# Attention scores as row-tiled products of 64 rows instead of a block diagonal of keys

## The edit

The rows of queries and keys are put in another order, so that rows 0 to 63 belong to the first group of keys and rows 64 to 127 to the second. Keys are kept once (`Kt`, no zeros), and each pair of heads takes two products of 64 rows and 256 columns, which write to two PSUM banks, instead of one of 128 rows and 512 columns. The order of heads in `P` and in the values step follows. The rotated rows of the keys now lie in two places, so the rotation on GpSimd runs over all 128 partitions, with tables that hold 1 and 0 in the rows that aren't rotated (written once), and the exchange of rows takes four small transfers instead of two. ScalarE copies the keys once instead of twice.

```diff
-    tk = sbuf(a1, "tk", [32, 2, 512], F32)
+    tk = sbuf(a1, "tk", [128, 2, 512], F32)
+    XP = sbuf(a1, "XP", [128, 512], F32)
...
-    Kbd = sbuf(a1, "Kbd", [128, 2, 5, 2, 128], BF16)
-    XP = sbuf(a1, "XP", [32, 512], F32)
+    Kt = sbuf(a1, "Kt", [128, 2, 5, 128], BF16)
...
             for g, lo in enumerate((0, 16)):
-                src = table_rows(lo, 8, 128 + 512 * i, 512)
-                e.dma_start(out=tq[:, g, :], in_=custom_ap(src, [[0, 16], [TL, 8], [1, 512]])).then_inc(
-                    *sig["tq%d" % g].inc(i))
+                src = custom_ap(table_rows(lo, 8, 128 + 512 * i, 512), [[TL, 8], [0, 8], [1, 512]])
+                for kv in range(2):
+                    e.dma_start(out=tq[64 * kv:64 * kv + 64, g, :], in_=src).then_inc(*sig["tq%d" % g].inc((i, kv)))
...
-            src = custom_ap(table_rows(0, 8, t0, n), [[0, 4], [TL, 8], [1, n]])
-            e.dma_start(out=tk[:, 0, 0:n], in_=src).then_inc(*sig["tk0"].inc(i))
-            for x in range(2):
-                src = custom_ap(table_rows(8 + 8 * x, 8, t0, n), [[0, 2], [TL, 8], [1, n]])
-                e.dma_start(out=tk[16 * x:16 * x + 16, 1, 0:n], in_=src).then_inc(*sig["tk1"].inc((i, x)))
+            for g, rows, reps in ((0, table_rows(0, 8, t0, n), 2), (1, table_rows(8, 16, t0, n), 1)):
+                src = custom_ap(rows, [[0, reps], [TL, 16 // reps], [1, n]])
+                for kv in range(2):
+                    e.dma_start(out=tk[64 * kv:64 * kv + 16, g, 0:n], in_=src).then_inc(*sig["tk%d" % g].inc((i, kv)))
...
-                for x in range(2):
-                    e.dma_start(out=XP[16 * x:16 * x + 16, 0:n], in_=Kc[16 - 16 * x:32 - 16 * x, 0:n]).then_inc(
-                        *sig["xk%d" % x].inc(i))
+                for x in range(4):
+                    lo = 64 * (x // 2)
+                    e.dma_start(out=XP[lo + 8 * (x % 2):lo + 8 * (x % 2) + 8, 0:n],
+                                in_=Kc[lo + 8 - 8 * (x % 2):lo + 16 - 8 * (x % 2), 0:n]).then_inc(*sig["xk%d" % x].inc(i))
...
-                    dst = custom_ap(q_d[i % 2, 16 * p], [[512, 8], [4096, 16], [1, 512]])
+                    dst = custom_ap(q_d[i % 2, 8 * p], [[64 * 4096, 2], [512, 64], [1, 512]])
...
                 for c2 in range(2):
-                    r = e.matmul(out=ps[:, b + c2, :], lhsT=qT[:, t % 2, 2 * j + c2, 128 * st:128 * st + 128],
-                                 rhs=Kbd[:, t % 2, st:st + 2, :, :].rearrange("p a b t -> p (a b t)"), start=True, stop=True)
+                    for kv in range(2):
+                        half = slice(64 * kv, 64 * kv + 64)
+                        r = e.matmul(out=ps[:, b + kv, 256 * c2:256 * c2 + 256],
+                                     lhsT=qT[half, t % 2, 2 * j + c2, 128 * st:128 * st + 128],
+                                     rhs=Kt[half, t % 2, st:st + 2, :].rearrange("p a t -> p (a t)"), start=True, stop=True)
...
-                for kv in range(2):
-                    dst = Kbd[:, 0, 0:1, kv, :] if i < 0 else Kbd[:, i % 2, 1:5, kv, :]
-                    act(dst, Kc[:, 0:128 * nb].rearrange("p (b t) -> p b t", b=nb), AF.Copy, scale=col(C_KV + kv)).then_inc(
-                        *sig["kad"].inc(i if kv else (i, "half")))
+                dst = Kt[:, 0, 0:1, :] if i < 0 else Kt[:, i % 2, 1:5, :]
+                e.copy(out=dst, in_=Kc[:, 0:128 * nb].rearrange("p (b t) -> p b t", b=nb)).then_inc(*sig["kad"].inc(i))
...
-                        r = act(P[:, i % 2, j // 2, hh, :], ps[:, b + c2, 128 * kv:128 * kv + 128], AF.Exp, scale=0.125,
-                                bias=nm[:, i % 2, 4 * j + 2 * c2 + kv:4 * j + 2 * c2 + kv + 1])
+                for kv in range(2):
+                    for c2 in range(2):
+                        hh = 4 * (j % 2) + 2 * kv + c2
+                        r = act(P[:, i % 2, j // 2, hh, :], ps[:, b + kv, 256 * c2:256 * c2 + 128], AF.Exp, scale=0.125,
+                                bias=nm[:, i % 2, 4 * j + 2 * kv + c2:4 * j + 2 * kv + c2 + 1])
...
-                    pair = ps[:, b:b + 2, :].rearrange("p c (a k t) -> p c a k t", a=2, k=2)
-                    old, new = pair[:, :, 0, :, :], pair[:, :, 1, :, :]
+                    pair = ps[:, b:b + 2, :].rearrange("p k (c a t) -> p k c a t", c=2, a=2)
+                    old, new = pair[:, :, :, 0, :], pair[:, :, :, 1, :]
...
-                tt(attn[:, m % 2, 256 * y:256 * y + 256].rearrange("p (h d) -> p h d", h=4), pv[:, :, 0:64],
-                   sm.unsqueeze(2).to_broadcast([128, 4, 64]), ALU.mult).then_inc(*sig["nrm"].inc(val))
+                tt(attn[:, m % 2, 256 * y:256 * y + 256].rearrange("p (c k d) -> p k c d", c=2, k=2),
+                   ps[:, bank_of[("pv",) + val], :].rearrange("p (k c d) -> p k c d", k=2, c=2)[:, :, :, 0:64],
+                   sm.rearrange("p (k c) -> p k c", k=2).unsqueeze(3).to_broadcast([128, 2, 2, 64]),
+                   ALU.mult).then_inc(*sig["nrm"].inc(val))
...
+                if (i, b) == last_unit:
+                    e.wait_ge(*mm.of(("z",) + last_unit))
+                    e.memset(tk[:, 0, :], 1.0).then_inc(*sig["tkz"].inc(0))
+                    e.memset(tk[:, 1, :], 0.0).then_inc(*sig["tkz"].inc(1))
+                    e.memset(XP[:], 0.0).then_inc(*sig["tkz"].inc(2))
...
-                for x in range(2):
+                e.wait_ge(*sig["tk0"].of((i, 1)))
+                for x in range(4):
                     e.wait_ge(*sig["xk%d" % x].of(i))
-                kr = Kc[0:32, 0:n]
+                kr = Kc[:, 0:n]
...
-                e.tensor_copy(out=Kbd[:, (i + 1) % 2, 0, :, :], in_=Kbd[:, i % 2, 4, :, :]).then_inc(*sig["kcy"].inc((i, 0)))
+                e.tensor_copy(out=Kt[:, (i + 1) % 2, 0, :], in_=Kt[:, i % 2, 4, :]).then_inc(*sig["kcy"].inc((i, 0)))
```

More of the change, by code:

```diff
@@ L51 @@
 C_MHALF = 67
-C_KV = 68
-NCST = 70
+NCST = 68
 R_BOUT = 0
@@ L95 @@
     "gz", "resid", "init1", "neg", "cmb", "mx", "nm", "den", "rcp", "nrm", "gate", "finV", "rt", "vd",
-    "idf", "mtri", "rs0", "rs", "uhead", "utail", "wtail", "chead", "ctail", "bmul", "ka", "kb", "kr", "kcy", "qad",
+    "idf", "mtri", "tkz", "rs0", "rs", "uhead", "utail", "wtail", "chead", "ctail", "bmul", "ka", "kb", "kr", "kcy", "qad",
     "dm", "pu", "pl", "fin",
@@ L104 @@
     + ["qd%d" % i for i in range(8)] + ["qr%d" % i for i in range(3)]
-    + ["xk%d" % i for i in range(2)] + ["pT%d" % i for i in range(2)]
+    + ["xk%d" % i for i in range(4)] + ["pT%d" % i for i in range(2)]
 )
@@ L377, in write_program @@
     tq = sbuf(a1, "tq", [128, 2, 512], F32)
-    tk = sbuf(a1, "tk", [32, 2, 512], F32)
+    tk = sbuf(a1, "tk", [128, 2, 512], F32)
+    XP = sbuf(a1, "XP", [128, 512], F32)
+    vec = sbuf(a1, "vect", [128, NVEC], F32)
     rt = sbuf(a1, "rt", [128, 4, 512], F32)
@@ L381, in write_program @@
     Kc = sbuf(a1, "Kc", [128, 512], F32)
-    vec = sbuf(a1, "vect", [128, NVEC], F32)
-    Kbd = sbuf(a1, "Kbd", [128, 2, 5, 2, 128], BF16)
-    XP = sbuf(a1, "XP", [32, 512], F32)
+    Kt = sbuf(a1, "Kt", [128, 2, 5, 128], BF16)
     vaug = sbuf(a1, "vaug", [128, 2, 5, 2, 65], BF16)
@@ L541, in _ @@
                     e.wait_ge(*sig["tb%d" % g].of(0))
+                e.wait_ge(*sig["tkz"].of(2))
                 tables_k(-1)
@@ L805, in _ @@
                     for kv in range(2):
-                        hh = 4 * (j % 2) + 2 * c2 + kv
-                        o = 128 * (2 * c2 + kv)
+                        hh = 4 * (j % 2) + 2 * kv + c2
+                        o = 128 * (2 * kv + c2)
                         e.matmul(out=ps[:, b, o:o + 65], lhsT=PU[:, u, hh, :], rhs=vaug[:, t % 2, st, kv, :], start=True,
@@ L945, in _ @@
                 b = bank_of[("sc", i, j)]
-                for c2 in range(2):
-                    for kv in range(2):
-                        hh = 4 * (j % 2) + 2 * c2 + kv
-                        r = act(P[:, i % 2, j // 2, hh, :], ps[:, b + c2, 128 * kv:128 * kv + 128], AF.Exp, scale=0.125,
-                                bias=nm[:, i % 2, 4 * j + 2 * c2 + kv:4 * j + 2 * c2 + kv + 1])
+                for kv in range(2):
+                    for c2 in range(2):
+                        hh = 4 * (j % 2) + 2 * kv + c2
+                        r = act(P[:, i % 2, j // 2, hh, :], ps[:, b + kv, 256 * c2:256 * c2 + 128], AF.Exp, scale=0.125,
+                                bias=nm[:, i % 2, 4 * j + 2 * kv + c2:4 * j + 2 * kv + c2 + 1])
                 r.then_inc(*sig["pexp"].inc((i, j)))
@@ L1123, in _ @@
                     for g in range(2):
-                        e.wait_ge(*sig["tq%d" % g].of(i))
+                        e.wait_ge(*sig["tq%d" % g].of((i, 1)))
                     if i:
@@ L1173, in _ @@
                     e.wait_ge(*sig["cmb"].of((i, j)))
-                    mx = ps[:, b, 256:260]
+                    mx = ps[:, b, 128:132]
                     e.tensor_reduce(out=mx, in_=old, axis=AX.X, op=ALU.max).then_inc(*sig["mx"].inc((i, j)))
@@ L1325, in _ @@
                 e.wait_ge(*sig["kcp"].of(i))
```

(14 more changed lines are left out.)

## The computation

```python
def odd_mixer(y, cos, sin, w_in, b_in, sinks, w_out, b_out):
    proj = y @ w_in + b_in
    q, k, v, z = jnp.split(proj, ...)          # 1024, 128, 128, 1024 columns
    q = partial_rotary(q.reshape(b, s, 16, 64), cos, sin)
    k = partial_rotary(k.reshape(b, s, 2, 64), cos, sin)
    attn = sliding_window_gqa_sinks(q, k, v.reshape(b, s, 2, 64), sinks)
    return (attn * jax.nn.silu(z)) @ w_out + b_out

def sliding_window_gqa_sinks(q, k, v, sinks):
    # blocks of 128 queries; kb, vb: the block before and the block itself
    scores = jnp.einsum("bnqkgd,bnskd->bnkgqs", qb, kb) * 64 ** -0.5
    scores = jnp.where(band, scores, -jnp.inf)  # 128 keys for each query
    m = jnp.maximum(jnp.max(scores, -1), sink)
    p = jnp.exp(scores - m)
    p = p / (jnp.sum(p, -1) + jnp.exp(sink - m))
    return jnp.einsum("bnkgqs,bnskd->bnqkgd", p, vb)
```

## Baseline

| | |
|---|---|
| median of 3 runs | 1545.3 us (1539.01 to 1545.6) |
| the profiled execution | 1540.57 us, span of its slowest core 1539.0 us |
| TensorE busy | 1428.0 us, 93% of the span |
| VectorE, ScalarE, GpSimd busy | 856.7, 703.0, 565.1 us |
| chain that ended last, by engine | PE 75%, issue 6%, DVE 6%, DMA 5%, ACT 4%, POOL 3% |
| the score products, L790 | 217 records of 256, 70.3 us, 393 ns each |

### Its profile

The page is one execution under the profiler, slowest core; times in us unless marked ns, Lnnn a source line. Parts: engine busy times, 40 slices in busy tenths (PEclk is TensorE's granted clock), DMA queues, the critical chain, the costliest instruction groups (busy, mean ns, idle before and its releaser), DMA issues.

```text
span 1539.0 us, 29713 instructions; the slowest of 8 cores (1524.0 to 1539.0 us)
## 1 busy us (share of the span) xinstructions
PE 1428.0 (93%) x8324; PEld 718.5 (47%) x8400; DVE 856.7 (56%) x1597; ACT 703.0 (46%) x1398; POOL 565.1 (37%) x943
## 2 busy tenths in 40 slices
PE   3999999999999999999999999879787999999884
PEld 2454444444444445646555444434434455455442
DVE  3355554653653653545555445247555777776774
ACT  4243442442443343424334323256554777677762
POOL 2421231231331331413223231144636566566454
PEclk9999999999999999999999999899998999999987
DMA  9994432441542432634242382368697676776532
GB/s 179 169 185 83 124 48 49 131 56 49 130 56 55 124 42 58 140 58 103 49 124 39 86 142 81 119 195 164 138 150 155 171 175 163 190 177 150 158 96 83
DMA packets 161576, 178.63 MB, mean 116 GB/s; under 512 B 115480, under 2 KB 125432, under 8 KB 157704
## 3 DMA queue, kind: packets, MB, share of 16 engines
q1 hardware_dynamic: 152776, 134.90, 33.7%
q0 software_dynamic: 8208, 41.42, 17.8%
q10 hardware_dynamic: 432, 0.41, 0.1%
HBM read 122.27 MB, written 67.78 MB: 123 GB/s over the span
## 4 chain that ended last, share of the span: by engine, by line
PE 75%; issue 6%; DVE 6%; DMA 5%; ACT 4%; POOL 3%; SPq 2%; DVEq 0%; ACTq 0%; POOLq 0%
PE ps L646 39%; PE ps L726 14%; PE ps L742 11%; PE ps L824 5%; PE ps L790 2%; DMA PF<-P 2%; ACT P L831 1%; DMA XP<-Kc 1%; PE ps L653 1%; ACT L831 1%; DVE SW L1069 1%; DMA qd<-qs 1%; PE ps L808 1%; PE ps L810 1%; SPq L613 1%
## 5 line engine op out<-in xcount | busy, mean ns | idle before, releaser
L646 PE MATMUL ps<-yT,we 128*128 128x512 bf16 (+1 forms) x3456 | 690.9, 362 | 0.0
L646 PEld LDWEIGHTS ps<-yT,we 128*128 128x128 bf16 x3456 | 337.2, 98 | 343.8 <-issue 2.8
L742 PE MATMUL ps<-yL,w 128*128 128x512 bf16 (+1 forms) x1096 | 253.4, 383 | 1.7 <-DVE y1s L971 1.5
L726 PE MATMUL ps<-wo,big 128*128 128x512 bf16 x1032 | 227.4, 379 | 6.4 <-DVE big L971 3.5
L831 ACT ACTIVATE P<-ps,nm 128x128 bf16<-128x128 f32 x512 | 144.6, 371 | 77.0 <-DVE nm L974 76.8
L971 DVE TENSOR_TENSOR h<-ps,h 128x512 f32<-128x512 f32 x130 | 89.2, 686 | 149.7 <-PE ps L726 136.6
L1304 POOL TENSOR_TENSOR big<-SW,SZ 128x512 bf16<-128x512 f32 (+1 forms) x72 | 94.8, 1317 | 208.5 <-DVE SW L971 208.5
L726 PEld LDWEIGHTS ps<-wo,big 128*128 128x128 bf16 x1056 | 103.0, 98 | 128.3 <-issue 7.4
L742 PEld LDWEIGHTS ps<-yL,w 128*128 128x128 bf16 x1096 | 104.4, 99 | 119.8 <-issue 9.6
L1069 DVE TENSOR_TENSOR_SCAN SW<-SU,wcar 128x512 f32<-128x512 f32 (+1 forms) x72 | 86.4, 1200 | 113.5 <-POOL SU L1287 94.4
L974 DVE SCALAR_TENSOR_TENSOR SZ<-SU,cstt,SZ 128x512 f32<-128x512 f32 (+1 forms) x144 | 101.8, 707 | 78.0 <-ACT SZ L831 66.1
(11 more groups left out here) (108 smaller groups left out, 1569.2 us busy)
## 6 DMA issues: line engine op xcount, KB each, us to landing
h<-x_ext SPq DMA_DIRECT2D x33, 512.0 KB, 5.5
h1d<-h SPq DMA_DIRECT2D x32, 512.0 KB, 2.9
h1d<-rowc POOLq DMA_DIRECT2D x32, 512.0 KB, 8.0
h<-h1d SPq DMA_DIRECT2D x32, 512.0 KB, 5.4
out<-h SPq DMA_DIRECT2D x32, 512.0 KB, 3.4
y1d<-y1s SPq DMA_DIRECT2D x33, 256.0 KB, 2.2
yL<-y1d SPq DMA_DIRECT2D x33, 256.0 KB, 5.3
we<-wB POOLq DMA_DIRECT2D x8, 1024.0 KB, 15.7
```

Of the source, the lines that this page charges most:

```text
L646: r = e.matmul(out=ps[:, b, 0:n], lhsT=wk[:, kc, :], rhs=src(kc), start=kc == 0, stop=kc == 7)
L726: r = e.matmul(out=ps[:, bk, :], lhsT=big[:, kc, 128 * st:128 * st + 128], rhs=wo[:, kc, 512 * nh:512 * nh + 512], start=o == 0, stop=o == 15)
L742: r = e.matmul(out=ps[:, b, 0:n], lhsT=wk[:, kc, :], rhs=src(kc), start=kc == 0, stop=kc == 7)
```

## Forecast, written ahead of the run

The prediction took TensorE to set most of the pace in the second layer. Of 18 us won on the path, 9 us went to changes of row grouping; 1545 less 9 gave 1536 us, range 1517 to 1559.

## Measured

Run time went up by 4.6%.

The kernel became slower: the ratio to the kernel before is 1.0464, 95% interval 1.0434 to 1.0495, so about 72 us of 1545. The profiled execution took 1616.1 us, its slowest core 1614.6 us.

The account below looks back on a forecast made before the run.

Parts of the forecast that it names:

- TensorE sets most of the pace in the second layer, so two thirds of what it saves counts: Second layer: chain of waits about 60% on TensorE's matmuls, 7.7% on score products; 18 us of the saving on the path.
- 27.5 us of products go, and a third of a full drain comes back for each change of row grouping: Score products: 27.5 of 55 us go, 18 on the path; 256 row changes cost 9 us, a third of 28.
- the extra table loads and exchange transfers may give back 1 us: SyncE's queue: two more table loads and two more exchange loads per tile, some 0.6 us apiece, giving back 1 us or so.
- a full drain for each change makes it slower, 1555 us: Score products: full emptying and a bared weight load lose 28 us against 18 won; slower by over 0.5% had chance 0.30.
- the rotation over 128 partitions: Key rotation on GpSimd: 128 partitions instead of 32 with the same columns, so the same time.
- the single copy of the keys: ScalarE: one copy of the keys instead of two saves 0.7 us for each of eight tiles, mostly off the path.
- the strided reads: VectorE and ScalarE reading PSUM: as many elements as before; a strided read changes little.

## Afterwards

### Why the prediction was wrong

The forecast was a gain of 9 us (1536 us, range 1517 to 1559). The kernel after took 1616 us, 4.64% more than before.

**The main cause, which the forecast did not have.** The change also rewrote the destination of the store that brings each tile's queries to memory: from an outermost dimension of 8 to one of 2. This store alone, put into the kernel before, took it to between 1603.23 and 1608.7 us, ratio 1.0382 (1.0320 to 1.0445); with the old destination put back alone, the kernel after took 1557.27 us, ratio 1.0064 (1.0028 to 1.0099). With the same bytes at the same new places, but each store cut into its two halves, the kernel after took 1559.21 us, ratio 1.0095. With the new shape a share of 0.14 of the 16 DMA engines is busy while it moves, two engines at 48 GB/s, where it was 0.54 at 191 GB/s. The step of the forecast that failed is this: it had no term for the store and doesn't name it, though the change rewrites its destination. The bytes and the runs of 1 KB are the same as before; the number of engines is not.

**How two engines hold up the whole kernel.** All but nine of layer 1's loads and stores are issued from one queue, in order. At the start of the layer four query stores held it for 9.44 us instead of 2.66, so the exchange of rotary rows and all that follows came late: the first scores started at 1026.07 us instead of 1010.69. After that a store seldom holds the queue by its issue (median 0.54 us, 0.62 before). The queue then stands still where it waits for a tile's stores to land before it reads them back: 58.0 us in layer 1 in the kernel after and 58.6 us in the kernel before with the new store, against 20.9 to 33.1 us in the kernel before and the four other kernels. At the end of one such wait, from 1091 to 1093 us, the share of busy DMA engines was 0.15, again two of 16. The transposes of the probabilities stand behind these waits: from issue to landing they took 5.5 us in the median after and 4.2 before. In layer 1 GpSimd waited 156.7 us for them after and 101.8 before:

```profile
POOL PU L1377 <- DMA PF<-P: 156.7, 30, 13.8
```

```profile
POOL PU L1369 <- DMA PF<-P: 101.8, 25, 11.4
```

(Total us, times, longest; first the kernel after.) How much of the loss comes by which of these waits wasn't separated. And after TensorE has waited, its granted clock is lower, so it works off what it has more slowly. In the kernel after it waited for a load of queries until 1101 us; the granted clock from 1101.7 to 1104 us was 0.53, about the lower level of 1.2 GHz, and from 1106 to 1113 us 1.00, which is 2.4 GHz. In the chain of waits eight products of 512 columns hold it for 2.97 us there, and some microseconds later for 1.73.

```profile
1102.84 2.97 PE ps L827 x8
...
1111.07 1.73 PE ps L742 x8
```

**The step: TensorE sets most of the pace in the second layer, so two thirds of what it saves counts.** True of the kernel before as a reading, but not a reason to look at TensorE alone. The chain there already had the transposes and the exchange at 10% together, in single pieces of up to 11.5 us; after the change the transposes alone hold 16.8% of it and the products of the projections 14.8%, where they held 5.8 and 32.7%.

**The step: 27.5 us of products go, and a third of a full drain comes back for each change of row grouping.** The mechanism was right, the price was off. The products of two row halves do overlap, but going over to 64 rows costs a gap of 0.09 us, and the group of four then takes 0.33 us instead of the 0.215 us that its columns need: 0.21 us for the two changes in a step, where the forecast allowed 0.11 us (a third of 0.16 us, twice). A step costs 0.42 us instead of 0.43: 0.21 us in each of 128 steps is 27 us, as much as the 27.5 us that the pairing was to win. With the row-tiled products alone the kernel took 1541.0 us, ratio 0.9971 (0.9938 to 1.0004): between nothing and the 9 us of the forecast, and no more can be said.

**The step: the extra table loads and exchange transfers may give back 1 us.** Mis-sized by more than ten times. With them alone the kernel before took 1558.8 us against 1542.76, ratio 1.0117 (1.0072 to 1.0162), so 16 to 18 us. The forecast counted four more of them for each tile, and there are five (two table loads of the queries, one of the keys, two of the exchange). It priced them at their issue time of 0.6 us each, which is about right (they hold the queue for 28 us more in layer 1), and put nearly all of it off the path, though the exchange stood on the chain at 4.1%. That step is what failed here.

**The rival: a full drain for each change makes it slower, 1555 us.** This way to slower had the wrong engine. The changes of row grouping do cost, but the pairing pays for them; the loss came from the transfers.

The parts add up: 3.82% for the store, 1.17% for the small transfers, less 0.29% for the products, make 4.70%, and 4.64% was measured. So close an agreement is luck: the intervals of the four ratios together leave some 0.9% either way, and the sum takes it that the parts simply add. Left open within that is what the rotation over 128 partitions, the single copy of the keys and the strided reads did. The rotation's operations lasted 1.27 us against 1.26 before, as forecast.

### What to carry to other kernels

When a change of layout alters the access pattern of a transfer, read its outermost dimension as a term of the sum: the same bytes in the same runs of 1 KB moved at 48 GB/s with an outermost dimension of 2 and at 191 GB/s with 8, and cutting the transfer in two gave 3.7 of 4.6% back. A slow transfer is charged to everything behind it in its queue, above all where the queue has to wait for its landing, so look at what else that queue carries. Small transfers aren't free because each is short: five more for each tile on a busy queue cost 1.17%. Row-tiled products are worth their columns only less the two changes of row grouping, here 0.21 us for each group; a group has to save clearly more than that before it pays, which no run here tried.

### What was not expected of the hardware

Transfers with too few DMA engines can hold the queue that issues them, and not only land late: four stores of 128 KB in a row took 9.44 us of SyncE's queue on two engines and 2.66 us on eight. It is no rule for each of them: 56 of the 64 stores on two engines were issued in under 1 us. Going over from products of 128 rows to products of 64 rows keeps the new weights from being loaded ahead: they started with their product instead of 0.21 us before it, the weight loads stood idle for 0.42 us, and TensorE lost 0.09 us at the entry and about 0.11 us up to the next product of 128 rows.
